# Halves of the second up block double-buffered and cut one tile ahead, weight sums at the head of VectorE's cycle, high matmuls first

**Profile.** The page is one execution under the profiler, slowest core; times in us unless marked ns, Lnnn a source line. Parts: engine busy times, 40 slices in busy tenths (PEclk is TensorE's granted clock), DMA queues, the critical chain, the costliest instruction groups (busy, mean ns, idle before and its releaser), DMA issues.

```text
span 2004.5 us, 37487 instructions
## 1 busy us (share of the span) xinstructions
PE 1901.5 (95%) x15280; PEld 1869.6 (93%) x15280; DVE 1321.0 (66%) x1889; ACT 900.8 (45%) x1271; POOL 197.8 (10%) x247
## 2 busy tenths in 40 slices
PE   7999999999989999999889999999998999999997
PEld 7999999999988999999889999999998899999996
DVE  6444434568777577577787577577777875766775
ACT  5222312455555354355465354354545553544543
POOL 1000000130200000001110000013202000000012
PEclk9999999999999999999989999999999999999998
DMA  5222222322244344353144344362223443444431
GB/s 203 85 103 86 86 92 95 107 83 74 95 116 134 109 127 148 95 147 133 63 121 136 107 127 147 97 180 95 77 93 94 126 136 98 136 127 116 137 127 46
DMA packets 63690, 225.83 MB, mean 113 GB/s; under 512 B 7152, under 2 KB 9488, under 8 KB 63552
## 3 DMA queue, kind: packets, MB, share of 16 engines
q1 hardware_dynamic: 52576, 184.87, 25.8%
q0 software_dynamic: 10976, 38.98, 10.7%
HBM read 221.52 MB, written 2.31 MB: 112 GB/s over the span
## 4 chain that ended last, share of the span: by engine, by line
PE 61%; DVE 12%; DMA 10%; issue 9%; ACT 7%; POOL 0%; SPq 0%; DVEq 0%; ACTq 0%; POOLq 0%
PE main L598 31%; PE main L739 10%; PE main L634 8%; DMA raw<-weights_dram 6%; DMA w_lo<-weights_dram 4%; PE aux L739 3%; PE aux L634 2%; PE aux L889 2%; DVE w_lo L1373 2%; ACT w_lo L1027 2%; ACT w_hi L985 2%; DVE tau L1470 1%; DVE tau L1476 1%; DVE x L1625 1%; ACT wx L1044 1%
## 5 line engine op out<-in xcount | busy, mean ns | idle before, releaser
L598 PE MATMUL main<-part_hi,w_hi 128*128 128x260 f32 x1888 | 383.2, 284 | 6.4 <-DVE tmp L1390 3.0
L598 PE MATMUL main<-part_hi,w_lo 128*128 128x260 f32 x1888 | 380.6, 283 | 0.0
L598 PE MATMUL main<-part_lo,w_hi 128*128 128x260 f32 x1888 | 379.9, 283 | 0.0
L1373 DVE TENSOR_TENSOR w_lo<-raw,w_hi 128x1024 fp32r<-128x1024 f32 (+1 forms) x203 | 258.0, 1273 | 92.5 <-ACT w_hi L985 88.9
L598 PEld LDWEIGHTS main<-part_hi,w_hi 128*128 128x128 f32 x1888 | 292.2, 189 | 9.0 <-issue 6.6
L634 PE MATMUL main<-part_hi,w_hi 128*128 128x260 f32 x792 | 234.0, 295 | 63.3 <-DMA w_lo<-weights_dram 53.2
L598 PEld LDWEIGHTS main<-part_hi,w_lo 128*128 128x128 f32 x1888 | 291.2, 189 | 0.0
L598 PEld LDWEIGHTS main<-part_lo,w_hi 128*128 128x128 f32 x1888 | 290.7, 189 | 0.0
L985 ACT ACTIVATE w_hi<-raw 128x1024 fp32r<-128x1024 f32 (+1 forms) x212 | 217.6, 1032 | 151.4 <-PE main L739 84.7
L634 PE MATMUL main<-part_lo,w_hi 128*128 128x260 f32 x792 | 228.1, 288 | 0.0
L634 PE MATMUL main<-part_hi,w_lo 128*128 128x260 f32 x792 | 227.8, 288 | 0.0
(11 more groups left out here) (253 smaller groups left out, 3647.8 us busy)
## 6 DMA issues: line engine op xcount, KB each, us to landing
raw<-weights_dram SPq DMA_DIRECT2D x344, 512.0 KB, 3.3
w_lo<-weights_dram POOLq DMA_DIRECT2D x66, 512.0 KB, 5.7
x<-x_in_dram SPq DMA_DIRECT2D x4, 520.0 KB, 7.3
y_out<-x SPq DMA_DIRECT2D x8, 260.0 KB, 2.6
mix<-p_in_dram POOLq DMA_DIRECT2D x2, 520.0 KB, 3.9
tau<-ln_dram POOLq DMA_DIRECT2D x2, 512.0 KB, 3.9
tau<-ws_dram POOLq DMA_DIRECT2D x2, 512.0 KB, 5.2
bs<-bs_dram POOLq DMA_DIRECT2D x2, 256.0 KB, 4.1
```

The costliest lines, as they stand in the source:

```text
L598: last = pe.matmul(ps[:, q, 0:HALF], ww[:, s, w], xx[:, k, q * HALF:(q + 1) * HALF], start=(a == 0 and b == 0), stop=(a == kts - 1 and b = ...
L1373: dve.tensor_tensor(w_lo[:, s, 0:c], raw[:, s, 0:c], w_hi[:, s, 0:c], ALU.subtract).then_inc(wlo, 1)
```

**Old kernel.**

| | before |
|---|---|
| median of 3 runs | 2014.01 us (2008.53 to 2018.9) |
| the profiled execution: its own time, its span | 2006.28 us, 2004.5 us |
| TensorE matmul busy | 1901.5 us (95%) |
| VectorE busy | 1321.0 us (66%) |
| ScalarE busy | 900.8 us (45%) |
| GpSimd busy | 197.8 us (10%) |
| mean granted TensorE clock | 0.987 |
| HBM traffic over the span | 112 GB/s |

**Reference program.**

```python
def swiglu(x, wg, wu, wd):
    return (jax.nn.silu(x @ wg) * (x @ wu)) @ wd
...
x = x + 0.5 * swiglu(rms_norm(x, n_ffn1[i]), w_ffn1_gate[i], w_ffn1_up[i], w_ffn1_down[i])
x = x + mix
x = x + 0.5 * swiglu(rms_norm(x, n_ffn2[i]), w_ffn2_gate[i], w_ffn2_up[i], w_ffn2_down[i])
gate = jax.nn.sigmoid(rms_norm(x, n_ple[i]) @ w_ple_gate[i])
x = x + gate * (p @ w_ple_proj[i])
```

**Patch.**

`wx` gets a second buffer, `wx_odd`, in the memory of the two squares buffers of the norm (`rs`); the running sum of squares moves to a tensor of its own. The halves for tile t+1 are written during tile t (`hi_b`, `lo_b`), and P3 waits for `hib_s` and, ahead of its low part, `wlo`. A product runs all matmuls of the high weight first and waits for the low weight only then. On VectorE the sums `tau3` and `tau4` move to the head of a tile's cycle, and `c22` ahead of `lo12`. At the start of a chunk the order of products, copies, the root and the reciprocal changes. `down_lo` with its semaphore gives way to `lo`.

```diff
@@ -130,9 +130,9 @@
 def products(tiles, t, name):
 
     if t == 0:
-        return {"P1": 1, "P2": 3, "P6": 5, "P5": 6, "P7": 7, "P4": 8}[name]
+        return {"P1": 1, "P2": 2, "P6": 4, "P5": 5, "P7": 6, "P4": 8}[name]
     if t == 1 and name in ("P1", "P2", "P6", "P5"):
-        return {"P1": 2, "P2": 4, "P6": 9, "P5": 10}[name]
+        return {"P1": 3, "P2": 7, "P6": 9, "P5": 10}[name]
     if name in ("P1", "P2", "P6", "P5"):
         return 10 + 6 * (t - 2) + {"P1": 1, "P2": 3, "P6": 5, "P5": 6}[name]
     if t == tiles - 1:
@@ -209,8 +209,12 @@
         xr, at = region(at, 2, XRW)
         praw, _ = region(at, 2, TOK)
         vt, at = region(at, NCH + 1, WA)
-        rs = sb("rs", [P, 3, TOK])
-        rs_sum = rs[:, 2, :]
+        with nc.sbuf_tensor("rs", [P, 2, TOK], F32) as rs:
+            pass
+        with nc.sbuf_tensor("wx_odd", [P, 2, HB], F32R) as wx_odd:
+            pass
+        sb("rs_home", [P, 2, TOK])
+        rs_sum = sb("rs_sum", [P, TOK])[:, :]
 
         def sq(n):
             return rs[:, n % 2, :]
...
-        wx_hi, wx_lo = wx[:, 0, :], wx[:, 1, :]
+
+        def wx_part(t, lo):
+            return (wx_odd if t % 2 else wx)[:, lo, :]
+
...
-            def product(ps, hi_w, lo_w, hi_x, lo_x, start, stop, k_wait=None):
+            def product(ps, hi_w, lo_w, hi_x, lo_x, start, stop, k_wait=None, low=None):
 
                 for k in range(KH):
                     if k_wait is not None:
                         k_wait(k)
                     w = slice(k * P, (k + 1) * P)
-                    for b, (ww, xx) in enumerate(((hi_w, hi_x), (hi_w, lo_x), (lo_w, hi_x))):
-                        last = pe.matmul(ps, ww[:, w], xx(k), start=(start and k == 0 and b == 0),
-                                         stop=(stop and k == KH - 1 and b == 2), skip_group_check=True)
+                    for b, xx in enumerate((hi_x, lo_x)):
+                        pe.matmul(ps, hi_w[:, w], xx(k), start=(start and k == 0 and b == 0),
+                                  stop=False, skip_group_check=True)
+                if low is not None:
+                    pe.wait_ge(*low)
+                for k in range(KH):
+                    last = pe.matmul(ps, lo_w[:, k * P:(k + 1) * P], hi_x(k), start=False,
+                                     stop=(stop and k == KH - 1), skip_group_check=True)
                 return last
 
             def seven_ffn(l, which, u0, g0):
@@ -669,20 +680,21 @@
                         else:
                             pe.wait_ge(c21_ev, S + t - 1)
                         pe.wait_ge(gate_hi, S + t + 1)
-                        pe.wait_ge(gate_lo[gate_slot(t)], 16 * ((S + t) // 2 + 1))
                         kw = (lambda k: pe.wait_ge(xlo, XT * stat + 2 * k + 1)) if first and t == 0 else None
-                        product(X(G, t), *gate_w(t, 0), *a11, True, False, kw).then_inc(prod, 1)
+                        product(X(G, t), *gate_w(t, 0), *a11, True, False, kw,
+                                (gate_lo[gate_slot(t)], 16 * ((S + t) // 2 + 1))).then_inc(prod, 1)
 
                     def P2(t):
                         kw = (lambda k: pe.wait_ge(xlo, XT * stat + 2 * k + 2)) if first and t == 0 else None
                         product(Y(G, t), *gate_w(t, 1), *a12, True, True, kw).then_inc(prod, 1)
 
                     def P6(t):
-                        pe.wait_ge(lo12_s, S + t + 1)
+                        pe.wait_ge(whi, n + 2 * t + 2)
                         pe.wait_ge(p1_copy, S + t + 1)
                         if first and t == 0:
                             pe.wait_ge(sx_lo, 2 * KH * (S // HT0 + 1))
-                        product(X(G, t), *slot_w(3, 1), *s2, False, False).then_inc(prod, 1)
+                        product(X(G, t), *slot_w(3, 1), *s2, False, False,
+                                low=(lo12_s, S + t + 1)).then_inc(prod, 1)
 
                     def P5(t):
                         if t >= 2:
@@ -691,26 +703,28 @@
 
                     def P7(t):
                         pe.wait_ge(u2_copy, S + t + 1)
-                        pe.wait_ge(lo34_s, S + t + 1)
-                        product(X(G, t), *slot_w(2, 0), *s3, False, False).then_inc(prod, 1)
+                        pe.wait_ge(hi34_s, S + t + 1)
+                        product(X(G, t), *slot_w(2, 0), *s3, False, False,
+                                low=(lo34_s, S + t + 1)).then_inc(prod, 1)
 
                     def P4(t):
                         pe.wait_ge(c22_ev, S + t + 1)
                         product(X(G, t), *slot_w(2, 1), *a22, False, True).then_inc(prod, 1)
 
                     def P3(t):
-                        pe.wait_ge(wlo, n + 2 * t + 2)
-                        product(Z(G, t), wx_hi, wx_lo, *s4, False, True).then_inc(unit, 2)
+                        pe.wait_ge(hib_s, S + t + 1)
+                        product(Z(G, t), wx_part(t, 0), wx_part(t, 1), *s4, False, True,
+                                low=(wlo, n + 2 * t + 2)).then_inc(unit, 2)
 
                     P1(0)
+                    P2(0)
                     P1(1)
-                    P2(0)
+                    P6(0)
+                    P5(0)
                     if first:
                         stat1(stat)
+                    P7(0)
                     P2(1)
-                    P6(0)
-                    P5(0)
-                    P7(0)
                     P4(0)
                     P6(1)
                     P5(1)
@@ -742,7 +756,7 @@
                         return last
 
                     P7(last_t)
-                    pe.wait_ge(dlo_s, 3 * (S // HT0) + c + 1)
+                    weights_in(d)
                     if first:
                         pe.wait_ge(std_s, stat + 1)
                     down_part(0, 0, 2, True)
@@ -1038,10 +1052,10 @@
                 act.wait_ge(wlo, n + 1)
                 act.activation(w_hi[:, 2, :], tau34, ACT.Copy).then_inc(hi34_s, 1)
 
-            def hi_b(n, T_):
+            def hi_b(n, t):
 
                 act.wait_ge(raw_in[(n + 1) % SLOTS], 16 * ((n + 1) // SLOTS + 1))
-                act.activation(wx_hi, raw_up(n, 1), ACT.Copy).then_inc(hib_s, 1)
+                act.activation(wx_part(t, 0), raw_up(n, 1), ACT.Copy).then_inc(hib_s, 1)
 
             def seven_ahead(j, n, T_):
 
@@ -1128,25 +1142,23 @@
                         act.wait_ge(hf_s, h + t + 1)
                         act.activation(hparts(l)[0][:, t, :], T(2 + t % 2), ACT.Copy).then_inc(hhi, 1)
 
+                    act.wait_ge(unit, n)
+                    hi12(n, S)
                     if first:
-                        copy_p1(0)
-                        copy_p1(1)
-                        act.wait_ge(unit, n)
-                        hi12(n, S)
                         sigma_hi(stat, KH - 1)
-                        root(stat)
                         act.wait_ge(sx_lo, 2 * KH * (S // HT0 + 1))
-                        hi_b(n, S)
-                    else:
-                        act.wait_ge(unit, n)
-                        hi12(n, S)
-                        hi_b(n, S)
-                        copy_p1(0)
-                        copy_p1(1)
+                    hi_b(n, 0)
+                    copy_p1(0)
+                    copy_p1(1)
                     gate(2)
                     copy_u2(0)
                     copy_p5(0)
+                    if first:
+                        root(stat)
                     hi12(n + 2, S + 1)
+                    if first:
+                        act.wait_ge(ssum_s, SUMS * (stat + 1))
+                    hi_b(n + 2, 1)
                     done(0, "P4")
                     hi34(n + 2, S + 1)
                     silu(0)
@@ -1155,9 +1167,9 @@
                     hi12(n + 4, S + 2)
                     for g in range(1, tiles - 1):
                         act.wait_ge(unit, n + 2 * g)
-                        hi_b(n + 2 * g, S + g)
                         gate(g + 2)
                         copy_p1(g + 1)
+                        hi_b(n + 2 * g + 2, g + 1)
                         h_hi(g - 1)
                         done(g, "P4")
                         hi34(n + 2 * g + 2, S + g + 1)
@@ -1167,10 +1179,8 @@
                         if g + 2 < tiles:
                             hi12(n + 2 * g + 4, S + g + 2)
                     t = tiles - 1
-                    act.wait_ge(unit, n + 2 * t)
-                    hi_b(n + 2 * t, S + t)
+                    gate(t + 2)
                     h_hi(t - 1)
-                    gate(t + 2)
                     silu(t)
                     h_hi(t)
                     done(t, "P4")
@@ -1497,10 +1507,10 @@
                 dve.wait_ge(hi34_s, T_ + 1)
                 dve.tensor_tensor(w_lo[:, 2, :], tau34, w_hi[:, 2, :], ALU.subtract).then_inc(lo34_s, 1)
 
-            def lo_b(n, T_, units=1):
+            def lo_b(n, T_, t):
 
                 dve.wait_ge(hib_s, T_ + 1)
-                dve.tensor_tensor(wx_lo, raw_up(n, 1), wx_hi, ALU.subtract).then_inc(wlo, units)
```

(41 more changed lines are left out.)

**Estimate beforehand.** TensorE was taken to set the time in the three feed-forward blocks, its 62.8 us of waits the ceiling. Gains of 30, 5, 8 and 3 us made 46, less 5 for new waits 41: 1973 us, range 1954 to 1999.

**Outcome.** Run time went down by 3.3%.

The changed kernel takes 1947.12 us (median of 4 runs, 1946.76 to 1949.78) against 2014.39 us before (4 runs, 2008.53 to 2018.9): a ratio of 0.9671, 95% interval 0.9644 to 0.9697, 67 us faster. The forecast was 1973 us with a range of 1954 to 1999 us: the right way, but the kernel gained 26 us more than forecast. The profiled execution of the kernel before was shorter than all four of these runs (2006.28 us), that of the changed kernel lies at its median (1947.16 us), so the two traces show 59.1 us of the 67 (spans of 2004.5 and 1945.4 us). The runs also lie closer together: 3 us apart instead of 10.

What follows compares the result with a forecast made beforehand.

Steps and rivals of the forecast that it cites:

- the ceiling: Feed-forward blocks with seven products for eight: TensorE's waits, 53.2 us for gates' low halves plus 9.6 for c22, bound the gain.
- The 4.18 us: From the VectorE cut that lets a raw up block go to its landing; given as why gates are late.
- Three things bring each gate 1 to 2 us earlier: Steady gates: earlier raw release, wx copy moved from between hi12 and gate, P1's eight high matmuls before the low half.
- 30 of the steady 38 us: Part of TensorE's waits for gates' low halves, away from block openings, forecast to go.
- the 1.8 us of the forecast: Average stall of TensorE at a gate, set against gates coming 1 to 2 us earlier.
- 3 us of clock: Gain forecast from less of the slow clock that follows the longer stalls: 3 us.
- 8 of the 9.6 us for c22: TensorE's wait for c22: 8 us forecast to go, since P2(1) now stands between P7(0) and P4(0).
- 5 us won and 5 us of new waits: Block openings: 5 of 15 us of gate waits go; 5 us allowed for new waits as hi12, sums and root change order.
- the longer ring: Slower case (0.05): VectorE longer by 0.9 us a tile; 66 tiles lose 59 us, gates return 41, about 2032 us.
- the 1.36 us to spare: VectorE's slack in a tile as the forecast gave it, with two sums now ahead of c12 and hidden.
- The sum of 41 us: Whole forecast gain: 46 us from gates, openings, c22 and clock, less 5 us for new waits at block openings.

**Why the prediction was wrong in size.**

The main cause of the 67 us is the early release of the raw up block: its slot is let go, and the next block loaded into it, a tile earlier. In the kernel before, VectorE waited 99.4 us in 39 places ahead of its first weight sum, and each of these sums began 0.08 us after a load into `raw` had landed; in the changed kernel it waits there nowhere. With the second `wx` buffer and its halves one tile ahead as the only change, the kernel took 1956.52 us, 57 us less than the kernel before beside it (2013.57 us), and its loops (the 48 steady tiles of the three blocks) had no stall. With the whole change but the release held late again it took 1977.06 us, 30 us more than the changed kernel. How much of the gain is the earlier start of the load and how much its shorter landing was not taken apart. The 9 us between the kernel with the second buffer alone and the changed one lie in the openings of the chunks (the first eleven products of each), and the new order there was not run alone.

- *TensorE sets the time in the three blocks, and its 62.8 us of waits there are the ceiling.* Right in kind. No matmul went, VectorE's busy time stayed (1321.0 and 1319.1 us), and 52.1 of the 59.1 us between the traces came out of the loops. But idle time is not the ceiling: the loops had 37.6 us of it, and gave 52.1. The profile counts idle time from the end of a matmul 0.28 us long, while matmuls in a row start 0.12 us apart, so each of the 29 waits there cost 0.16 us more than its idle time, 42.2 us in all.
- *The raw block lands 4.18 us after it is let go, so the sum, ScalarE's high halves of it and the gate come late.* Right in kind, too narrow. The 4.18 us are a piece of the chain; that load took 5.1 us from issue to landing, and it was read from a stretch in which TensorE was full. Where tiles stalled, the slot was let go at 590.24 us, the load took 7.5 us, the sum began at 597.98 us, and VectorE stood idle for 3.76 us of that. The forecast also priced the gate only. All that stands behind the sum on VectorE is held up with it: with the high matmuls run first as the only change, which shortened the wait for gates from 53.2 to 19.8 us, the wait for c22 (the sum on VectorE that the product P4 needs) rose from 9.6 to 32.3 us and the kernel gained 9 us.
- *Three things bring each gate 1 to 2 us earlier: the release, the wx copy out of ScalarE's way, and 0.9 us of high matmuls; 30 of the steady 38 us go.* This step failed: it priced as a lead of 1 to 2 us what ended the wait. One of the three did it. With the old product order put back into the changed kernel it took 1947.45 us, the same, and with the wx copy left between the high halves of the sums and the gate the second buffer still cleared the loops; moving that copy alone was not tried. All 36.6 us of the gates' waits in the loops went (26 of 1.4 us on average; the 1.8 us of the forecast counts the openings). In one tile of the changed kernel the gate's low half was issued at 1042.49 us and took 6.3 us, and the product that needs it began at 1050.60 us, 1.8 us after it had landed. Stalls in the loops fell from 42.2 to 2.3 us. With the 3 us of clock the forecast had at most 33 us for the loops, which gave 52.1; the openings gave 8.5 us where it had 8.
- *3 us of clock.* Near in the whole by luck, wrong where it counts. Matmuls that followed each other at 0.15 to 0.26 us in stretches of granted clock 0.5 cost 7.6 us in the loops before (what exceeds 0.12 us each) and nothing after, but 1.6 us more at the openings of the blocks and 3.1 us more in the rest of the program, 2.8 us less in all.
- *8 of the 9.6 us for c22.* Right: 7.8 us. The 5.5 us at the openings of the blocks and the 3.1 us at those of the six later chunks went, and the loops have 1.8 us in place of 1.0. The later openings fell from 101.9 to 95.4 us.
- *At the openings of the blocks 5 us won and 5 us of new waits.* Near in the net by luck: 13.1 us of waits for gates went (16.6 to 3.5), 14.7 us of new waits came, for the copy of P1 and the input's low halves, and the openings took 77.7 us in place of 79.7.
- *VectorE could become the longer ring.* It did not. It is busy for 8.48 of 10 us in the full stretches (the 1.36 us to spare that the forecast gave a tile were to spare in 10 us), and its old order in the changed kernel gave 1947.52 us, the same.
- *The sum of 41 us was set against the median.* The trace that it was read from was an execution of 2006.28 us, 8 us under the median of 2014.39 us. So 59 us were to be found in that trace, and 8 us more lay in how much longer the other executions are; no trace here shows these. Part of it may be clock: in 15 other executions of that kernel the mean granted clock goes from 0.987 in the shortest (2001.57 us) to 0.980 in the longest (2021.1 us), while the changed kernel has 0.986 or 0.987 in all four.

**What to carry to other kernels.**

When an in-order engine waits for a load, follow all that stands behind the wait before pricing one consumer of it; a cover put at one consumer (the gate) sends the stall to the next (c22). Look for who holds the buffer: a second buffer of 4 KB per partition for the two halves of one half block let a ring of four slots run a tile ahead and was worth 57 us of 67. And read the landing time where the stall is, not where the engine is full, and from issue to landing.

**What the runs showed of the hardware.**

In the kernel before, loads of the same size land later, and they are let go closer together. The transfers by line from 566 to 655 us (KB each, median us to landing), before:

```profile
raw<-weights_dram SPq DMA_DIRECT2D x17, 512.0 KB, 5.5
w_lo<-weights_dram POOLq DMA_DIRECT2D x6, 512.0 KB, 7.1
```

and after:

```profile
raw<-weights_dram SPq DMA_DIRECT2D x17, 512.0 KB, 3.4
w_lo<-weights_dram POOLq DMA_DIRECT2D x5, 512.0 KB, 6.2
```

Before, the `wx` cut and the sum that ends 1.2 us after it let two raw loads go (issued at 602.92 and 604.13 us) right behind a gate's accumulating transfer (issued at 602.32 us); after, raw loads are spread over the tile (issued at 1035.73, 1041.47 and 1045.78 us). The Trainium skill, "DMA: Bandwidth & Descriptors", section "Queues, rings and completion order", says that each DMA engine takes turns between the queues that have work for it; the landing times of 5.5 against 3.4 us agree with that, though no run here took the queues apart.

A stall can cost more than itself. Busy time by stretch before, around one of the longest stalls in a loop (2.50 us, ended at 634.0 us):

```profile
630.00:634.00 4.00, 1.65 (x15) 1.48 (x13) 0.09 (x1) 0.39 (x1) 0.00 (x0) 1.00 0.89 281
...
634.40:637.80 3.40, 3.40 (x19) 3.40 (x18) 3.21 (x5) 2.18 (x3) 0.00 (x0) 0.52 0.00 1
637.80:641.00 3.20, 3.20 (x28) 3.20 (x28) 2.52 (x6) 1.15 (x3) 0.00 (x0) 0.98 0.11 17
```

After 1.65 us of work in 4 us the granted clock is 0.52 and 19 matmuls start in 3.40 us, where 28 start in the 3.20 us behind at 0.98. The Trainium skill, "TensorE: Matmul & The Clock Gate", section "Part 1: The HAM clock gate", names two levels, 1.2 and 2.4 GHz; the 0.52 agrees with the lower. The mean clock of the whole span, 0.987 before and after, hides this: in stretches of granted clock 0.5 the matmuls at 0.15 to 0.26 us cost 5.9 us less in the products of the three blocks (13.8 and 7.9 us) and 3.1 us more in all others (1.5 and 4.6 us). Not every long stall was followed by it: behind one of 2.61 us, ended at 1086.2 us, the clock stayed at 1.
